# Delta layer's triangular inverse: correcting one of two mirrored inverses and transposing it into the other

**Profile.** One profiled execution on the slowest core, in us unless ns is written; L12 is line 12 of the kernel. 1 busy time (PEld: TensorE's weight loads), 2 busy tenths in 40 slices (PEclk: granted clock), 3 DMA queues, 4 the chain that ended last, 5 costly groups with the idle time before them and its releaser, 6 DMA issues.

```text
span 3171.8 us, 44800 instructions
## 1 busy us (share of the span) xinstructions
PE 3111.5 (98%) x15968; PEld 2594.6 (82%) x15968; DVE 1479.3 (47%) x2218; ACT 727.5 (23%) x1449; POOL 1735.3 (55%) x987
## 2 busy tenths in 40 slices
PE   8999999999999999999999999999999999999997
PEld 7888875788888979888888888657888888788886
DVE  3332367755546335342243313677565472354323
ACT  1110224422221423110121103234222223231102
POOL 6666552533346745666666675525333567366663
PEclk9999999999999999999999999999999999999998
DMA  4223221211122322223323232212111224122321
GB/s 155 99 95 103 97 94 40 73 61 54 54 80 87 128 73 87 99 93 106 100 88 99 93 107 97 80 47 74 54 54 54 89 91 133 60 92 94 99 100 60
DMA packets 81191, 272.95 MB, mean 86 GB/s; under 512 B 8432, under 2 KB 16912, under 8 KB 81040
## 3 DMA queue, kind: packets, MB, share of 16 engines
q1 hardware_dynamic: 75808, 264.27, 25.2%
q10 hardware_dynamic: 5088, 5.96, 0.6%
q0 software_dynamic: 144, 0.66, 0.1%
HBM read 268.73 MB, written 2.12 MB: 85 GB/s over the span
## 4 chain that ended last, share of the span: by engine, by line
PE 95%; DVE 2%; issue 1%; ACT 1%; DMA 0%; DVEq 0%; ACTq 0%; SPq 0%
PE acc L628 82%; PE aux L628 12%; PE aux L889 1%; DVE xl L1743 0%; ACT xf L1331 0%; DVE xf L1822 0%; ACT xh L1331 0%; DMA xf<-in_xT 0%; DVE ml L1743 0%; PE aux L1259 0%; DVE xf L1825 0%; DVE xf L1768 0%; ACT tmp L1331 0%; ACT L1331 0%; PE aux L1090 0%
## 5 line engine op out<-in xcount | busy, mean ns | idle before, releaser
L599 POOL TENSOR_TENSOR wl<-raw,wh 128x1024 fp32r<-128x1024 f32 x496 | 1213.1, 2447 | 80.1 <-ACT wh L1331 40.0
L602 POOL TENSOR_SCALAR wh<-raw 128x1024 fp32r<-128x1024 f32 x480 | 522.9, 1089 | 1315.8 <-PE acc L628 902.0
L628 PE MATMUL acc<-xh,wh 128*128 128x512 f32 (+1 forms) x2688 | 1016.3, 382 | 17.7 <-ACT xh L1331 14.9
L628 PE MATMUL acc<-xh,wl 128*128 128x512 f32 (+1 forms) x2688 | 987.0, 372 | 0.0
L628 PE MATMUL acc<-xl,wh 128*128 128x512 f32 (+1 forms) x2688 | 948.3, 371 | 0.0
L628 PEld LDWEIGHTS acc<-xh,wh 128*128 128x128 f32 x2688 | 513.2, 191 | 127.0 <-issue 38.6
L628 PEld LDWEIGHTS acc<-xh,wl 128*128 128x128 f32 x2688 | 513.5, 191 | 78.6 <-issue 1.9
L628 PEld LDWEIGHTS acc<-xl,wh 128*128 128x128 f32 x2688 | 488.0, 190 | 87.6
L1743 DVE TENSOR_TENSOR hl<-tmp,hh 128x512 f32 x88 | 238.0, 2705 | 81.9 <-ACT hh L1331 81.9
L628 PE MATMUL acc<-hl,wh 128*128 128x512 f32 (+1 forms) x704 | 264.5, 376 | 0.0
L628 PE MATMUL acc<-hh,wl 128*128 128x512 f32 (+1 forms) x704 | 264.5, 376 | 0.0
(11 more groups left out here) (287 smaller groups left out, 3932.1 us busy)
## 6 DMA issues: line engine op xcount, KB each, us to landing
raw<-in_stream SPq DMA_DIRECT2D x496, 512.0 KB, 3.3
xf<-in_xT SPq DMA_DIRECT2D x2, 1024.0 KB, 10.3
bias<-rel_scratch ACTq DMA_DIRECT2D x2, 1024.0 KB, 6.1
mraw<-in_memT ACTq DMA_DIRECT2D x2, 1024.0 KB, 6.1
out_xT<-xf SPq DMA_DIRECT2D x16, 128.0 KB, 1.7
gate_w<-in_gate_w ACTq DMA_DIRECT2D x2, 512.0 KB, 5.1
const<-in_const POOLq DMA_DIRECT2D x1, 640.0 KB, 6.3
sc<-in_ba_w ACTq DMA_DIRECT2D x2, 256.0 KB, 5.2
```

Of the source, the lines that this page charges most:

```text
L599: pool.tensor_tensor(wl[:, s, :], raw[:, s, :], wh[:, s, :].bitcast(F32), ALU.subtract).then_inc(unit_split, 1)
L602: pool.tensor_scalar(wh[:, s, :], raw[:, s, :], 1.0, 0.0, ALU.mult, ALU.add).then_inc(hi_step, 1)
L628: return pe.matmul(out, w, x, start=start, stop=stop, skip_group_check=True)
```

**Old kernel.**

| | before |
|---|---|
| median of 3 runs | 3173.13 us |
| profiled execution | 3173.57 us |
| its span | 3171.8 us |
| TensorE matmul busy | 3111.5 us (98%) |
| weight loads busy | 2594.6 us (82%) |
| VectorE busy | 1479.3 us (47%) |
| ScalarE busy | 727.5 us (23%) |
| GpSimd busy | 1735.3 us (55%) |
| granted TensorE clock | 0.991 |

**Task.**

```python
m = jnp.einsum('nbhid,nbhjd->nbhij', kb, kc) * decay
m = jnp.where(idx[:, None] > idx[None, :], m, 0.0) + jnp.eye(CHUNK, dtype=m.dtype)
rhs = jnp.concatenate([vc * bc[..., None], kb * jnp.exp(G)[..., None]], axis=-1)
sol = lax.linalg.triangular_solve(m, rhs, left_side=True, lower=True, unit_diagonal=True)
...
def step(state, inp):          # scanned over the chunks
    v_new = u_i - jnp.einsum('bhck,bhkv->bhcv', w_i, state)
    o = (jnp.einsum('bhck,bhkv->bhcv', qd, state) + jnp.einsum('bhij,bhjv->bhiv', qk_i, v_new))
    state = state * gl[..., None, None] + jnp.einsum('bhck,bhcv->bhkv', kd, v_new)
```

**Modification.** At levels 1 to 5 the matmuls q and the subtraction n are gone. Once VectorE has corrected `tt`, TensorE transposes its four blocks (nt) into the bank that q used, and ScalarE copies them to `tmp[0]` (n). The fills are placed anew: one ahead of p, of qt and, at levels 2 to 5, of nt; a head's sum stays 16. On ScalarE the steps beside levels 2, 3 and a part of those beside level 4 move behind n.

```diff
-FILL |= {f"p{s}": 2 if 1 < s < LEVELS - 1 else 1 for s in range(1, LEVELS)}
-FILL |= {f"q{s}": 1 for s in range(1, LEVELS - 1)} | {f"qt{LEVELS - 1}": 1}
+FILL |= {f"{x}{s}": 1 for x in ("p", "qt") for s in range(1, LEVELS)}
+FILL |= {f"nt{s}": 1 for s in range(2, LEVELS - 1)}
...
 def act_beside(s, n, p):
-    return {1: only(n, "exp_g", "th1"), 2: only(n, "decay_exp", "kd_exp", "last_exp", "sq1", "th0"), 3: only(n, "sq0"),
-            4: [(n - 1, "std")] + only(n, "th2") + only(p, "z_th")}.get(s, [])
+    return {1: only(n, "exp_g", "th1"), 4: [(n - 1, "std")]}.get(s, [])
+
+
+def act_behind(s, n, p):
+    return {2: only(n, "decay_exp", "kd_exp", "last_exp", "sq1", "th0"), 3: only(n, "sq0"),
+            4: only(n, "th2") + only(p, "z_th")}.get(s, [])
...
@@ TensorE @@
                         if s > 1:
-                            dve(h, f"n{s - 1}")
+                            act(h, f"n{s - 1}")
...
-                        filled(h, f"q{s}" if s < LEVELS - 1 else f"qt{s}")
+                        filled(h, f"qt{s}")
                         act(h, f"p{s}")
...
-                        if s < LEVELS - 1:
-                            for c in range(CH):
-                                last = mm(tiles(B7)[:, c, :], tt[:, c, :], tiles(tmp[2])[:, c, :])
-                            done(last, h, f"q{s}")
                         for c in range(CH):
                             last = mm(tiles(B6)[:, c, :], tiles(tmp[2])[:, c, :], tt[:, c, :])
                         done(last, h, f"qt{s}")
+                        if s < LEVELS - 1:
+                            filled(h, f"nt{s}")
+                            dve(h, f"t{s}")
+                            for c in range(CH):
+                                last = pe.transpose(tiles(B7)[:, c, :], tt[:, c, :], ident)
+                            done(last, h, f"nt{s}")
...
@@ ScalarE @@
                         pe_(h, f"p{s}")
                         done(fn(tmp[2][:, :], B4, ACT.Copy), h, f"p{s}")
                         beside(s, h + 1, h - 1)
+                        if s < LEVELS - 1:
+                            pe_(h, f"nt{s}")
+                            done(fn(tmp[0][:, :], B7, ACT.Copy), h, f"n{s}")
+                        behind(s, h + 1, h - 1)
...
@@ VectorE @@
                         if s not in DVE_LATE:
                             beside(s, h + 1, h - 1)
-                        if s < LEVELS - 1:
-                            pe_(h, f"q{s}")
-                            done(tt_(tmp[0][:, :], tmp[0][:, :], B7, ALU.subtract), h, f"n{s}")
                         pe_(h, f"qt{s}")
                         done(tt_(tt[:, :, :], tt[:, :, :], tiles(B6), ALU.subtract), h, f"t{s}")
```

More of the change, by code:

```diff
@@ L295, in pe_core @@
     for s in range(1, LEVELS):
-        steps += (only(h - 1, "o_spread") if s == LEVELS - 1 else []) + only(h, f"p{s}") + beside(s) + (only(h, f"q{s}") if s < LEVELS - 1 else []) + only(h, f"qt{s}")
+        steps += (only(h - 1, "o_spread") if s == LEVELS - 1 else []) + only(h, f"p{s}") + beside(s) + only(h, f"qt{s}")
+        steps += only(h, f"nt{s}") if s < LEVELS - 1 else []
     return steps
@@ L305, in act_beside, with act_core @@
 def act_beside(s, n, p):
-    return {1: only(n, "exp_g", "th1"), 2: only(n, "decay_exp", "kd_exp", "last_exp", "sq1", "th0"), 3: only(n, "sq0"),
-            4: [(n - 1, "std")] + only(n, "th2") + only(p, "z_th")}.get(s, [])
-def act_core(h, beside):
-    return only(h, "vk", "inv0") + [x for s in range(1, LEVELS) for x in only(h, f"p{s}") + beside(s)]
+    return {1: only(n, "exp_g", "th1"), 4: [(n - 1, "std")]}.get(s, [])
+def act_behind(s, n, p):
+    return {2: only(n, "decay_exp", "kd_exp", "last_exp", "sq1", "th0"), 3: only(n, "sq0"),
+            4: only(n, "th2") + only(p, "z_th")}.get(s, [])
+def act_core(h, beside, behind):
+    steps = only(h, "vk", "inv0")
+    for s in range(1, LEVELS):
+        steps += only(h, f"p{s}") + beside(s) + (only(h, f"n{s}") if s < LEVELS - 1 else []) + behind(s)
+    return steps
 def act_tail(h, ahead):
@@ L337, in dve_core @@
         steps += only(h, f"c{s + 1}") if s < LEVELS - 1 else []
-        steps += (beside(s) if s not in DVE_LATE else []) + (only(h, f"n{s}") if s < LEVELS - 1 else []) + only(h, f"t{s}")
+        steps += (beside(s) if s not in DVE_LATE else []) + only(h, f"t{s}")
         steps += beside(s) if s in DVE_LATE else []
@@ L348 @@
 DN_PE = delta_steps(lambda n: only(n, "kk", "k_turned"), pe_beside, pe_core, pe_tail, lambda p: only(p, "rms_cols", "o_spread"))
-DN_ACT = delta_steps(lambda n: only(n, "kg"), act_beside, act_core, act_tail, lambda p: [(HN, "std")] + only(p, "z_th", "y_hi"))
+DN_ACT = delta_steps(lambda n: only(n, "kg"), lambda s, n, p: act_beside(s, n, p) + act_behind(s, n, p),
+                     lambda h, both: act_core(h, lambda s: act_beside(s, h + 1, h - 1), lambda s: act_behind(s, h + 1, h - 1)),
+                     act_tail, lambda p: [(HN, "std")] + only(p, "z_th", "y_hi"))
 DN_DVE = only(0, "conv1", "conv0") + delta_steps(lambda n: only(n, "m", "c0", "kd"), dve_beside, dve_core, dve_tail,
@@ L1560, in beside, with behind @@
                         done(fn(y_sum[:, :], dc[:, 1, :], ACT.Tanh, scale=0.5), n, "th1")
+                    if s == 4:
+                        if n < HN:
+                            pe_(n, "norm_cols")
+                        else:
+                            pe_(p, "rms_cols")
+                        roots(0 if n < HN else 2, 3 if p >= 0 else 2, n - 1)
+                def behind(s, n, p):
+                    dc, hc = dc2[n % 2], hc2[n % 2]
                     if s == 2 and n < HN:
@@ L1575, in beside @@
                         if n < HN:
[L1576 to L1580, removed]
                             dve(n, "conv2")
@@ L1594, in delta @@
                     beside(s, 0, -1)
+                    behind(s, 0, -1)
                 keys_out(0)
```

**Outcome.** The edit cost 0.69% of the run time.

The kernel became slower by 0.69%: 3195.02 us median of four runs (3192.59 to 3199.32) against 3173.65 us, ratio 1.0069 with a 95% interval of 1.0057 to 1.0081. The profiled execution took 3195.32 us, its span is 3193.3 us, and the mean granted TensorE clock in it is 0.987 where it was 0.991.

The account below looks back on a forecast made before the run. TensorE, busy 98% of the span, was taken to bound the kernel. The sum was 3173 - 18 (saved work) + 8 (level 1) + 22 (level 3) + 11 (level 5) = 3196 us, range 3170 to 3212.

Parts of the forecast that it names:

- Saving on TensorE: Levels 1 to 5: removing q (0.85 us) for four transposes (0.35 us) saves 0.45 us a level, about 18 us over 40.
- The rival reading: TensorE's three small groups a level and transposes cost what q saved: about 3195 us, no variant under 3173; no chance given.
- Level 1: Transpose without a fill: TensorE stands for the tail of qt, t and a semaphore, about 1.0 us, 8 in all.
- The cover before the change: Between levels in the delta layer: before, n and t had two fills and the next p to finish in.
- Level 3: VectorE late with t3 after decay, silu product, convolution and late exponential: 3.7 us stall, three heads, two layers, 22 us.
- Level 5: A slow product like level 3's stands ahead of t5 in three heads: 1.9 us each, 11 us in all.
- The way to the other side: Slow products run at 0.69 us, exponential not late, only the level-1 stall stays: about 3163 us; faster given 0.18.

**Why the prediction was right, and which of its terms were off.**

The main cause of the slowdown is that TensorE, which bounds the kernel, now stands at the transposes and waits for VectorE's correction of `tt`: 27.1 us in both layers, 19.9 of them at level 3, where VectorE must first finish the next head's decay, silu product and convolution. With the convolution put behind the level-4 correction and the decay's exponential put back ahead of ScalarE's copy into `tmp[0]`, those level-3 waits were gone, and the kernel took 3163.3 us instead of 3195.0, less than the 3173.6 before the change.

- The time, 3196 us forecast and 3195.0 measured, and the direction were right. The sum was right partly by luck: one term was much too large and another was missing.
- Saving on TensorE, forecast 18 us: a level without waits takes 6.39 us instead of 6.79, so 16 us. The rival reading, that three small groups cost what q saved, falls with the 3163.3 us.
- Level 1, forecast 8 us of waiting: eight listed waits of 0.78 us, 6.2, or 1.09 us each from start to start. A fill there, against a kernel with the same fill at the head's start, was worth 8.7 us in time, so the forecast was close.
- The cover before the change, given as two fills and the next p for both corrections: by the fill table it was two fills between most levels for that of `tmp[0]`, and three fills and p for that of `tt`. No term of the sum was worked out from it.
- Level 3, forecast 22 us, as six waits of 3.7 us (the terms given add up to 3.6): 19.9, as four of about 2.9 us and two of 4.21. Both parts named for it, the convolution and the late exponential, showed. With the convolution alone out of the way the wait fell from 2.87 to 0.16 us (3167.9 us in all); with the exponentials alone back ahead of the copy it fell to 0.89 (3176.6 us). The first heads' waits are longer by two gate steps of VectorE, 1.3 us, which the forecast did not name.
- Level 5, forecast 11 us: 0.9. This step failed. It took for granted that a product which took 2.8 us before would take as long after. In the kernel after the products ahead of the level-5 correction in the second head took 0.69 us each, because GpSimd began its next work only behind them. With a fill moved, they met its subtraction again, one took 2.9 us, and waits of 1.8 us stood at level 5 in three heads of each layer: the size forecast, but in another schedule.
- Left out: the clock. Behind the waits of 4.21 us the matmuls ran for some 5 us at 1.2 GHz, and over both layers' heads the shortfall grew from 9.0 to 19.0 us. Less what fell into the waits themselves, these are 8.4 us, and they took the place of most of the overpriced level 5. With a fill moved to the head's start the longest wait was 1.8 us, but the sum still 25.4, and the kernel took 3185.0 us: nearly the same idle, 10 us less.
- The way to the other side that was named, products at 0.69 us and the exponential in time, is about what the two moves brought by other means: 3163 us forecast for it, 3163.3 measured. In the kernel as changed it didn't come about.

How far GpSimd sets the level-3 wait isn't settled to the microsecond: moving the fills alone, with the level-1 waits left in, took 10 us off the time. It moved GpSimd's subtraction and, in the first heads, the gate steps at once, and no run took the two apart.

**What to carry to other kernels.**

An operation taken off the busiest engine is worth its time only if what replaces it asks nothing later of a slower chain: here 16 us of matmuls went, and a transpose that needs the correction at once brought 27 us of waiting and 8 us of a lower clock. Before such a change, read in the timeline how late the engine that must answer is at each place, and move its side work behind the answer first. And a duration that stretched because two engines met holds only for that schedule; price it as a range.

**What was not expected of the hardware.**

A VectorE operation with two SBUF inputs stood still while GpSimd subtracted: on 8 columns it took 1.74 us in the second head and 1.88 in the first and ended 0.02 and 0.03 us behind the subtraction, on 512 columns 2.27 us, and 0.68 us where the two didn't meet. The Trainium skill, page "SBUF — State Buffer", section "Who interferes with whom", states that the shared port pair of the two engines is an exclusive lock; by that rule the operation's length hardly matters once it has to wait, and the trace agrees, with 1.74 us for a sixty-fourth of the columns.

In the first heads the lower clock followed idle of 4.21 us, of 3.70 us with the product cut to eight columns, of 2.21 us with the exponentials ahead of the copy, and no wait of 1.5 us or less in the other runs. So the length of the wait alone doesn't settle it: in the kernel after, three of the four waits of 2.9 us had full speed right behind them (matmuls 0.23 us apart after 747.66 us in the second head), and the lower clock came there only after the single-column matmuls of the norms, which already had it before the change.
